# Two bias transfers of a hybrid decoder layer issued by GpSimd instead of SyncE

## The diff under test

SyncE no longer issues the bias transfers. GpSimd issues them behind its four fills: both wait for the rows to be stored, the first also for `unit_done` 3 and the second for `unit_done` 6. The source, the target and the semaphores that the readers wait for stay.

```diff
--- before.py
+++ after.py
@@ -234,7 +234,7 @@
 
 SHARE_ON_VECTOR = 2
 
-BIAS_AT = (7, 10)
+BIAS_AFTER = (3, 6)
 REL = 3 * P
 
 
@@ -491,19 +491,8 @@
             sp.dma_start(bias_rows, rows).then_inc(rows_stored, 16)
             sp.dma_start(fix[:, :, :], fixed.rearrange("p (n k) -> p n k", n=2)).then_inc(fixed_loaded, 16)
 
-            def load_bias(hf):
-
-                if hf == 0:
-                    sp.wait_ge(rows_stored, 16)
-                heads = slice(4 * hf, 4 * hf + 4)
-                sp.dma_start(bias[:, heads, 0:2, :].rearrange("p n b k -> p n (b k)"),
-                             bass.AP(tensor=bias_rows.tensor, offset=4 * hf * REL + 1,
-                                     ap=[[1, P], [REL, 4], [1, 2 * P]])).then_inc(bias_loaded[hf], 16)
-
             stores = {U_DOWN + DOWN_PARTS * (d + 1) + SLOTS + RAW_SLOTS - 2: d for d in range(KD)}
             for u in range(HALVED + 1, UNITS):
-                if u in BIAS_AT:
-                    load_bias(BIAS_AT.index(u))
                 load(u)
                 if u in stores:
                     store(stores[u])
@@ -519,6 +508,13 @@
             pool.memset(halo_table, 0.0).then_inc(table_zeroed, 1)
             pool.memset(mean_branch[:, :], 1.0 / CONV_WIDTH)
             pool.memset(mean_eps[:, :], EPS / D_MODEL).then_inc(consts_set, 1)
+            pool.wait_ge(rows_stored, 16)
+            for hf in range(2):
+                pool.wait_ge(unit_done, BIAS_AFTER[hf])
+                heads = slice(4 * hf, 4 * hf + 4)
+                pool.dma_start(bias[:, heads, 0:2, :].rearrange("p n b k -> p n (b k)"),
+                               bass.AP(tensor=bias_rows.tensor, offset=4 * hf * REL + 1,
+                                       ap=[[1, P], [REL, 4], [1, 2 * P]])).then_inc(bias_loaded[hf], 16)
             for u in range(UNITS):
                 if not rest_on_vector(u):
                     weight_rest(pool, u, rest_by_pool, POOL_STEP)
```

## What the kernel has to compute

```
u = rms_norm(h, g); proj = u @ w_in            # gates, conv input, q, k, v
y_conv = gate_b * causal_dwconv(gate_c * hc, conv_w)
bias = rel_table[bucket(t - s)]                # (heads, 128 queries, 256 keys)
logits = (q @ k.T) * 64**-0.5 + bias           # blocks of 128 queries, window 128
p = softmax with a learned sink; y_attn = p @ v
h = h + concat(rms_norm(y_conv), rms_norm(y_attn)) @ w_out
u = rms_norm(h, g2); up = causal_dwconv(u @ w_up, w) + b
h = h + (silu(g) * val) @ w_down
```

## Baseline

| | |
|---|---|
| time, median of 3 runs | 307.83 us (307.75 to 307.85) |
| the profiled execution | 308.16 us, span of its slowest core 306.1 us |
| spans of the 8 cores | 304.5 to 306.1 us |
| TensorE busy | 301.0 us (98%) |
| VectorE, ScalarE, GpSimd busy | 238.9, 179.2, 67.3 us |
| moved by DMA | 52.61 MB, 172 GB/s in the mean |

### Profiler output for the unedited kernel

One profiled execution on the slowest core, in us unless ns is written; L12 is line 12 of the kernel. 1 busy time (PEld: TensorE's weight loads), 2 busy tenths in 40 slices (PEclk: granted clock), 3 DMA queues, 4 the chain that ended last, 5 costly groups with the idle time before them and its releaser, 6 DMA issues.

```text
span 306.1 us, 5986 instructions; the slowest of 8 cores (304.5 to 306.1 us)
## 1 busy us (share of the span) xinstructions
PE 301.0 (98%) x2387; PEld 291.3 (95%) x2387; DVE 238.9 (78%) x439; ACT 179.2 (59%) x318; POOL 67.3 (22%) x48
## 2 busy tenths in 40 slices
PE   8999999999999999999999999999999999999996
PEld 6988899889999999999999999999999999999996
DVE  2597979798979885999999999999999965555510
ACT  4686887584667665766656657567566453333310
POOL 1000000000000000666466466456453000000000
PEclk9999999999999999999999999999999999999999
DMA  6987765315643863556556555555555669777300
GB/s 126 271 287 240 149 208 168 109 69 161 194 137 114 234 196 103 179 203 203 178 170 197 180 175 192 168 195 184 170 188 149 175 178 282 207 204 200 96 19 17
DMA packets 17271, 52.61 MB, mean 172 GB/s; under 512 B 1843, under 2 KB 4188, under 8 KB 17244
## 3 DMA queue, kind: packets, MB, share of 16 engines
q1 hardware_dynamic: 17200, 52.18, 56.1%
q10 hardware_dynamic: 44, 0.05, 0.4%
HBM read 51.16 MB, written 1.06 MB: 171 GB/s over the span
## 4 chain that ended last, share of the span: by engine, by line
PE 90%; DVE 4%; DMA 3%; SPq 2%; issue 0%; ACT 0%
PE psum L531 28%; PE psum L533 28%; PE psum L532 28%; DMA w_raw<-w_main 3%; PE psum L671 1%; PE psum L627 1%; SPq L484 1%; PE psum L648 1%; PE psum L550 1%; DVE w_lo L428 1%; SPq L480 1%; DVE w_lo L979 0%; DVE u_lo L1023 0%; DVE scratch L1029 0%; DVE scratch L1034 0%
## 5 line engine op out<-in xcount | busy, mean ns | idle before, releaser
L531 PE MATMUL psum<-u_hi,w_hi 128*128 128x258 f32 (+2 forms) x496 | 144.8, 292 | 0.7 <-DVE u_lo L1023 0.2
L532 PE MATMUL psum<-u_lo,w_hi 128*128 128x258 f32 (+2 forms) x496 | 141.6, 285 | 0.0
L533 PE MATMUL psum<-u_hi,w_lo 128*128 128x258 f32 (+2 forms) x496 | 141.4, 285 | 0.0
L767 ACT ACTIVATE w_hi<-w_raw 128x1024 fp32r<-128x1024 f32 (+1 forms) x91 | 93.8, 1033 | 36.6 <-PE psum L533 33.3
L428 POOL TENSOR_TENSOR w_lo<-w_raw,w_hi 128x512 fp32r<-128x512 f32 x40 | 66.1, 1671 | 164.1 <-ACT w_hi L767 164.1
L428 DVE TENSOR_TENSOR w_lo<-w_raw,w_hi 128x1024 fp32r<-128x1024 f32 (+1 forms) x71 | 84.2, 1190 | 21.9 <-ACT w_hi L767 21.9
L531 PEld LDWEIGHTS psum<-u_hi,w_hi 128*128 128x128 f32 x496 | 94.0, 189 | 3.7 <-issue 1.8
L532 PEld LDWEIGHTS psum<-u_lo,w_hi 128*128 128x128 f32 x496 | 94.1, 190 | 0.3
L533 PEld LDWEIGHTS psum<-u_hi,w_lo 128*128 128x128 f32 x496 | 94.3, 190 | 0.0
L531 PE MATMUL psum<-g_hi,w_hi 128*128 128x256 f32 (+1 forms) x240 | 67.9, 283 | 0.0
L533 PE MATMUL psum<-g_hi,w_lo 128*128 128x256 f32 (+1 forms) x240 | 67.5, 281 | 0.0
(11 more groups left out here) (124 smaller groups left out, 206.6 us busy)
## 6 DMA issues: line engine op xcount, KB each, us to landing
w_raw<-w_main SPq DMA_DIRECT2D x67, 512.0 KB, 3.5
w_raw<-w_down SPq DMA_DIRECT2D x16, 448.0 KB, 4.3
w_raw<-w_down SPq DMA_DIRECT2D x8, 512.0 KB, 4.4
w_raw<-w_main SPq DMA_DIRECT2D x6, 256.0 KB, 6.0
bias<-bias_rows SPq DMA_DIRECT2D x2, 512.0 KB, 7.8
out<-h SPq DMA_DIRECT2D x8, 128.0 KB, 4.3
x_gains<-x SPq DMA_DIRECT2D x3, 260.0 KB, 7.4
x_gains<-x SPq DMA_DIRECT2D x1, 504.0 KB, 9.3
```

The costliest lines, as they stand in the source:

```text
L531: pe.matmul(o, hi, a_hi, start=first, stop=False)
L532: pe.matmul(o, hi, a_lo, start=False, stop=False)
L533: return pe.matmul(o, lo, a_hi, start=False, stop=last)
L767: act.activation(w_hi[:, u % SLOTS, 0:n], w_raw[:, u % RAW_SLOTS, 0:n], ACT.Copy).then_inc(w_hi_done, 1)
```

## Forecast, written ahead of the run

TensorE was taken to bound the kernel, busy 301.0 of 306.1 us. ScalarE's likeliest wait of 3 us less 2.2 us slack gave 0.8 us; 307.83 + 0.8 is about 308.6 us, range 307.5 to 310.8.

## Measured

Slower: a run takes 0.83% more time than it did.

With both bias transfers on GpSimd the kernel takes 310.64 us (median), against 307.84 us for the kernel before on the same chip: ratio 1.0083, 95% interval 1.0069 to 1.0098. 307.84 times 0.0083 is 2.6 us. The median of all executions is a little higher than the ratio says, since the ratio leaves disturbed ones out.

The account below looks back on a forecast made before the run.

Parts of the forecast that it names:

- TensorE bounds the kernel: TensorE, busy 301.0 of 306.1 us and throughout 30 to 80 us, leaves no gain; a wait there isn't won back.
- The first bias goes out at about 23.9 us: First bias waits for unit 2, lands at 30.3 to 33.1 us, before ScalarE's line 811 at 34.28 us.
- the weights behind them start earlier: Two 0.43 us issues leave SyncE's queue; ScalarE waits only 0.75 us for a weight, at 41.47 us; no gain counted.
- The second bias, issued at 38.7 us: Waits for unit 5; ScalarE wants it at 44.24 us and stands 1 to 4.5 us, likeliest 3.
- The extra microsecond for GpSimd's pieces: Second bias lands about 1 us later if GpSimd needs time to make its 512 pieces; an estimate.
- 2.2 us are slack: Between ScalarE's second bias wait and TensorE's third score at 51.89 us, about 2.2 us of the wait is absorbed.
- the two gaps: The slack's parts, 0.9 and 1.36 us, on the path from ScalarE's root through VectorE's scaling to TensorE's third score.
- the 0.8 us of the sum: Loss at TensorE's third score: ScalarE's likeliest wait of 3 us less 2.2 us of slack.

## Afterwards

### Why the time came out in the range and the cause was another one

The weights come in units of 512 KB, numbered in the order of use; ScalarE rounds each, VectorE computes its rest, and both do all their work in one fixed order. The main cause of the loss is the first of the two bias transfers, also 512 KB: it now goes out some 0.6 us ahead of the load of weight unit 7 instead of 4.2 us ahead, and the two are on the way at once. From 25 to 30 us on the slowest core the bias's queue moved 475 KB and SyncE's queue 409 KB in the 4 KB packets of the weights, where it had moved 684 KB before. Unit 7 landed 9.1 us after its issue (5.5 us on that core before), ScalarE stood 2.24 us for it, the keys and a bank of the matmul results came free late, TensorE paused 1.77 us ahead of the first score, and then it ran 3.2 us at a granted clock of 0.5. With the first transfer alone on GpSimd the kernel lost 0.35% (0.14 to 0.55%); with the second alone nothing (ratio 1.0002); with both there and the first one unit earlier nothing (1.0005); with unit 7's rounding and rest behind the work for the first score nothing that can be measured (1.0008, on the chip where the change itself showed 1.0045).

Step by step:

- "TensorE bounds the kernel; there is nothing to gain, and a wait put on it is not won back": right. Behind the second score the interval to the third is that of before (10.33 and 10.35 us), and on the slowest core, number 3, the 2.85 us that the third score came later than on that core before are still there at the end (2.9 us).
- "The first bias goes out at about 23.9 us and lands before ScalarE's mask": right for the bias itself (issued at 23.2 us, landed at 32.7, the mask ran at 34.96 us without waiting for it). This is nevertheless the step that failed. It asked only whether the moved transfer reaches its own reader in time, and not what it does to the transfer beside it. Load 7 took 9.1 us to land instead of 5.5 us on that core.
- "With the two issues out of SyncE's queue the weights behind them start earlier; no gain is counted for it": the zero was right, the earlier start did not come. On the slowest core load 10, which had stood behind the second bias, went out 7.2 us behind load 7 in both kernels, and load 7 went out 10.9 us ahead of the first score on most of the cores that don't pause, in both.
- "The second bias, issued at 38.7 us, lands at 45.1 to 47.9 us or 1 us later, and ScalarE stands for 1 to 4.5 us, likeliest 3": too long. It was issued at 36.7 to 40.5 us, landed in 5.2 to 7.6 us, with the DMA engines 45% busy from 40 to 50 us on the slowest core, and ScalarE waited 0.3 to 2.1 us on six cores and not at all on two. The extra microsecond for GpSimd's pieces wasn't there: sent at about 19 us, the first transfer landed in 6.7 to 7.9 us from GpSimd and in 5.9 to 8.2 us from SyncE.
- "Of ScalarE's wait 2.2 us are slack, 0.8 us are lost at the third score": the path was well read and the slack slightly too long. With unit 7's work moved out of the way the waits were 1.36 to 2.95 us, and the third score came in time up to 1.76 us, 0.05 to 0.2 us late from 1.99 to 2.14 us, and 0.8 and 1.0 us late at 2.75 and 2.95 us, so the slack is about 1.9 us. A part of the difference is the hand-over between the engines, which the two gaps were read without: 0.04 and 0.14 us on the slowest core of that run. In the changed kernel the one wait beyond it (2.13 us) made a third score 0.2 us late, on a core that ended 4.1 us ahead of the slowest: the 0.8 us of the sum were not what the time was made of.
- 308.6 us were predicted, as 0.8 us of loss; 2.6 us were measured in the first comparison and 0.45% of 307.1, that is 1.4 us, on the second chip. The range of 307.5 to 310.8 us held the 310.64 us by luck: the cause of the loss was not in the sum.
- The clock was not in the sum at all. Half the clock from 38.30 to 41.54 us is 15 matmuls at 0.22 instead of 0.12 us, about 1.4 us. The granted clock in the stage from 38 to 42 us is 0.57 in the mean, that is, in part of it the lower of the two levels (1.2 instead of 2.4 GHz), after the 1.77 us pause.

The Trainium skill, "TensorE: Matmul & The Clock Gate", Part 1, tells of a gate that lets half of the clock's pulses through when TensorE has been less busy. The slow stretch behind the pause agrees with it: the granted clock was 0.50 from 38.3 to 41.5 us, and it was 0.22 instead of 0.12 us from matmul to matmul.

What stays open: a pause doesn't always bring the clock down. With 1.77 us it fell on one core; with 1.61, 1.50, 1.46 and 1.36 us in other runs it did not. In the first comparison the slowest core had lost clock in six of eight executions, on the second chip in one of nine. What separates the two, the chip, the length of the pause or its place in time, was not tried. Nor is a clock near 0.994 a sign of the change alone: the kernel before showed it on its slowest core in 3 of 42 executions on the two later chips. And how often a core loses the race between the two transfers is known from one traced execution of each kernel and from the spans of the others.

### What to carry to other kernels

A transfer moved in time costs not where it lands but where it travels: look for the load that it now runs beside, follow that load to its first waiter in the fixed order of an engine, and ask what stands behind that waiter. A weight needed by TensorE some 10 us later can still stop it now, if its preparation stands in an in-order engine ahead of work that is needed at once. And in a kernel measured by the slowest of eight cores, a pause that most cores escape is paid in full by the one that doesn't.

### What the runs showed of the hardware

- A weight load issued about a microsecond behind a bias transfer of the same 512 KB mostly landed late, in one queue and in two. In the runs that left the first bias at its early moment (3.8 to 5.1 us ahead), with the second one on GpSimd, load 7 took 4.3 to 5.9 us (16 cores of two runs); in the kernel before, with the bias 4.2 to 4.3 us ahead, it took 3.9 to 6.8 us on seven cores and 8.1 us on the one whose bias itself took 10.1 us; with the bias 0.4 to 1.1 us ahead in SyncE's own queue, 5.8 to 9.0 us; with the bias 0.6 to 1.2 us ahead on GpSimd, 4.9 to 9.1 us.
- With the bias on GpSimd a few tenths decide. Where load 7 was issued ahead of it or at most 0.4 us behind it, it landed in 3.2 to 5.1 us (eight cores over the four runs that had the first bias there behind unit 2); a GpSimd issue is 0.75 to 0.90 us long, a SyncE issue of the same transfer mostly 0.39 to 0.44 us.
- The Trainium skill, "DMA: Bandwidth & Descriptors", section "Queues, rings and completion order", says that each DMA engine takes turns between the queues it has work for, a packet at a time. That agrees with the late landing of load 7 beside a transfer of GpSimd's queue; the late landing in a single queue needs no such rule. There the load's packets stand behind the bias's: on the slowest core of the run with the late transfer in SyncE's queue, load 7 was issued at 23.3 us and the first packet of 4 KB started at 28.4 us, when 424 of the bias's 512 packets of 1 KB had started.
- GpSimd's transfers were not slower than SyncE's. At the same moment (about 19 us) the first one landed in 6.7 to 7.9 us from GpSimd and in 5.9 to 8.2 us from SyncE (6.4 to 10.1 us in the kernel before). They were cut otherwise: 144 packets a transfer on GpSimd's queue (128 of 4 KB and 16 of 4 bytes), 528 fewer on SyncE's for each one that moved away (17,200, 16,672 and 16,144 packets with two, one and none of them there).
